# Shared expert weight buffers for routing and experts, and rotary tables made in the mixing

## The edit

One object holds the raw buffer and the first of two pairs of split buffers over routing and experts. SyncE loads the six pieces of the first expert (number 0) in the routing, and GpSimd makes both the high and the low parts there. To make room, the routing keeps two pieces of its transposed embedding rows instead of four, and reuses two buffers for its scan. The first pair of chunks is written out ahead of the loop; in chunk 0 ScalarE's copies for the next expert stand behind each SiLU, and VectorE's subtractions behind the four gated products. Two loads for the second expert go ahead of the first transposes, the other four behind them. Each tile's gather waits only for its own zeroed row buffer. The rotary tables are made in the mixing, by 15 steps on GpSimd spread over five of its steps and two sines on ScalarE. The diff, cut to its core:

```diff
         spare_t = C.y_rows.rearrange("(t p) d -> t p d", p=P)
+        rot.open(m)
...
+            rot.load(nc, sp, A)
...
             steps(sp, step)
+            rot.store(sp)
+            sp.wait_ge(rot.stored, 32)
...
                     wait(pool, xl_done, s - 1)
                     pool.tensor_tensor(rsx[:, i:i + 1], msx[:, i:i + 1], C.minus_half[:], ALU.pow).then_inc(rsx_done, 1)
+                if isinstance(s, int) and s in rot.parts:
+                    for part in rot.parts[s]:
+                        rot.angles(pool, part)
...
             def step(s, r):
+                if isinstance(s, int) and s == NT - RING:
+                    rot.sines(act)
...
+            rot.frequencies(dve)
...
+class ExpertWeights:
+
+
+    def __init__(self, nc, A, layer, stack):
+        m = Mem(nc, f"ew{layer}", stack)
+        self.layer = layer
+        self.raw = m.sb("raw", [P, NCHUNK, WCHUNK])
+        self.hi = [m.sb("w_hi0", [P, NCHUNK * WCHUNK], BF16)]
+        self.lo = [m.sb("w_lo0", [P, NCHUNK * WCHUNK], BF16)]
+        self.raw_loaded = [m.sem(f"raw_loaded{c}") for c in range(NCHUNK)]
+        self.hi_done, self.pool_lo, self.dve_lo = m.sems("hi_done pool_lo dve_lo")
+        halves = "l e (h k p) n -> (l e h) p k n"
+        self.src = [A[n].rearrange(halves, p=P, k=WCHUNK // w)
+                    for n, w in (("w_exp_gate", F), ("w_exp_up", F), ("w_exp_down", D))]
+
+    def other(self, m):
+
+        self.hi.append(m.sb("w_hi1", [P, NCHUNK * WCHUNK], BF16))
+        self.lo.append(m.sb("w_lo1", [P, NCHUNK * WCHUNK], BF16))
+
+    def load(self, sp, c, e):
+
+        part, half = divmod(c, 2)
+        sp.dma_start(self.raw[:, c, :].rearrange("p (k n) -> p k n", k=WCHUNK // (D if part == 2 else F)),
+                     self.src[part][self.layer * 2 * NE + 2 * e + half]).then_inc(self.raw_loaded[c], 16)
...
         one_hot = [m.sb(f"one_hot{c}", [P, NT, NE]) for c in (0, 1)]
         both = m.sb("both", [P, NT, NE])
         total = m.sb("total", [P, NT, NE])
-        scan = [m.sb(f"scan{c}", [P, NT, NE]) for c in (0, 1)]
+        scan = [both, el]
...
         PIECE = 8
+        PIECES = 2
...
             for k in range(KPLE):
                 sp.dma_start(wu_raw[k][:], A["w_ple_up"][layer][k * P:(k + 1) * P, :]).then_inc(wu_ld[k], 16)
-            for i in range(NT // PIECE):
-                sp.dma_start(pT[i][:].rearrange("p t h k n -> p t (h k n)"),
-                             C.pT_rows[i * PIECE:(i + 1) * PIECE].rearrange("t p n -> p t n")).then_inc(pT_ld[i], 16)
+            def pieces(i0, i1):
+                for i in range(i0, i1):
+                    wait(sp, up_mm, 2 * PIECE * (i - PIECES + 1))
+                    sp.dma_start(pT[i % PIECES][:].rearrange("p t h k n -> p t (h k n)"),
+                                 C.pT_rows[i * PIECE:(i + 1) * PIECE].rearrange("t p n -> p t n")).then_inc(pT_ld[i % PIECES], 16)
+
+            pieces(0, PIECES)
+            for c in range(NCHUNK):
+                W.load(sp, c, 0)
             for t in range(NT):
                 sp.wait_ge(up_done, 2 * t + 2)
+                if t % PIECE == PIECE - 1 and t // PIECE + PIECES < NT // PIECE:
+                    pieces(t // PIECE + PIECES, t // PIECE + PIECES + 1)
                 sp.dma_start(up_t[t], up_out[t % UP][:]).then_inc(up_st[t % UP], 16)
             for i in range(UP):
...
                 pool.tensor_tensor(wu[:, 1, k, :], wu_raw[k][:], wu[:, 0, k, :], ALU.subtract).then_inc(wu_lo_done, 1)
+            for c in range(NCHUNK):
+                w = slice(c * WCHUNK, (c + 1) * WCHUNK)
+                pool.wait_ge(W.raw_loaded[c], 16)
+                pool.tensor_copy(W.hi[0][:, w], W.raw[:, c, :]).then_inc(W.hi_done, 1)
+            for c in range(NCHUNK):
+                w = slice(c * WCHUNK, (c + 1) * WCHUNK)
+                pool.wait_ge(W.hi_done, c + 1)
+                pool.tensor_tensor(W.lo[0][:, w], W.raw[:, c, :], W.hi[0][:, w],
+                                   ALU.subtract).then_inc(W.pool_lo if c < POOL_CHUNKS else W.dve_lo, 1)
...
@@ -816,7 +867,9 @@
         def chunks(eng, chunk):
 
             full = eng.value_load(C.full_pairs[0:1, 0:1], min_val=NE // 2 - 1, max_val=MAX_CHUNKS // 2 - 1)
-            with eng.Fori(0, full) as i:
+            for u in (0, 1):
+                chunk(u, u, True, True)
+            with eng.Fori(1, full) as i:
                 for u in (0, 1):
...
-            if rot:
-                rot.load(nc, sp, A)
-            e = table(sp, 2, 0, 0, NE - 1)
-            for c in range(NCHUNK):
-                load(0, c, e)
+            e = table(sp, 2, 1, 0, NE - 1)
+            for c in range(2):
+                wait_split(sp, 0, c)
+                W.load(sp, c, e)
             sp.wait_ge(gathered, 16 * CT)
             turn_x(0)
-            e = table(sp, 2, 1, 0, NE - 1)
-            for c in range(NCHUNK):
+            for c in range(2, NCHUNK):
                 wait_split(sp, 0, c)
-                load(1, c, e)
-            if rot:
-                rot.store(sp)
+                W.load(sp, c, e)
             full = chunks(sp, chunk)
...
 
             def chunk(q, u, follows, refill):
-                if follows:
+                first_chunk = isinstance(q, int) and q == 0
+                if follows and not first_chunk:
                     first = table(act, 0, q, 0, MAX_TILES)
                     act.wait_ge(down_mm, first * 2 + DOWN_OPEN)
                     for c in (4, 5):
@@ -905,17 +949,18 @@
                     act.wait_ge(gate_mm, KF * q + f + 1)
                     act.wait_ge(a_mul, KF * q + f + 1)
                     act.activation(silu[f % 2][:], ps_gate[f % 2][:, 0:CW], ACT.Silu).then_inc(silu_done, 1)
+                    if first_chunk:
+                        hi_part(1, 1, f)
+                if first_chunk:
+                    for c in (4, 5):
+                        hi_part(1, 1, c)
                 if refill:
                     act.wait_ge(up_mm, KF * q + KF)
...
 
-            for c in range(NCHUNK):
-                hi_part(0, 0, c)
-            if rot:
-                rot.sines(act)
-            for c in range(4):
-                hi_part(1, 1, c)
+            act.wait_ge(zeroed, 4)
+            act.sem_inc(zeroed_seen, 1)
             chunks(act, chunk)
...
                 for t in range(CT):
+                    if isinstance(q, int) and q == 0:
+                        pool.wait_ge(row_filled, t + 1)
                     pool.indirect_dma_start(xrow[:, t, :], None, C.hn_rows,
                                             bass.IndirectOffsetOnAxis(ap=token[:, t:t + 1], axis=0),
                                             bounds_check=T - 1, oob_is_err=False).then_inc(gathered, 16)
@@ -940,10 +987,7 @@
...
-            pool.wait_ge(row_filled, CT)
             gather(0)
-            for c in range(POOL_CHUNKS):
-                lo_part(pool, 0, 0, c, pool_lo)
             pool.wait_ge(xT_turned, 16 * table(pool, 0, 1, 1, MAX_TILES + 1))
             pool.sem_inc(turn_seen, 1)
             gather(1)
...
             for t in range(CT):
                 dve.memset(xrow[:, t, :], 0.0).then_inc(row_filled, 1)
+            dve.sem_inc(silu_done, 2)
+            dve.sem_inc(a_mul, 2)
             for i in (0, 1):
-                dve.memset(ps_gate[i][:, 0:CW], 0.0).then_inc(silu_done, 1)
-                dve.memset(ps_up[i][:, 0:CW], 0.0).then_inc(a_mul, 1)
+                dve.memset(ps_gate[i][:, 0:CW], 0.0).then_inc(zeroed, 1)
+                dve.memset(ps_up[i][:, 0:CW], 0.0).then_inc(zeroed, 1)
             dve.sem_inc(y_done, Y_OPEN)
             dve.sem_inc(a_done, A_OPEN)
             dve.sem_inc(y_stored, Y_OPEN)
-
-            if rot:
-                rot.angles(dve)
...
             def chunk(q, u, follows, refill):
                 for f in range(KF):
                     gated(q, f)
-                    if follows and f < NCHUNK - POOL_CHUNKS:
+                    if follows and f < NCHUNK - POOL_CHUNKS and not (isinstance(q, int) and q == 0):
                         lo_part(dve, q + 1, 1 - u, POOL_CHUNKS + f, dve_lo)
+                if isinstance(q, int) and q == 0:
+                    for c in range(POOL_CHUNKS, NCHUNK):
+                        lo_part(dve, 1, 1, c, dve_lo)
                 first = table(dve, 0, q, 0, MAX_TILES)
+                tiles = table(dve, 3, q, 1, CT)
                 dve.wait_ge(y_stored, first * 16 + Y_OPEN)
-                with dve.Fori(0, table(dve, 3, q, 1, CT)) as j:
+                dve.sem_inc(room_seen, 1)
+                with dve.Fori(0, tiles) as j:
                     for n in (0, 1):
                         dve.wait_ge(down_mm, 2 * (first + j) + n + 1 + DOWN_OPEN)
                         dve.tensor_copy(y[:, bass.ds(j, 1), 512 * n:512 * n + 512].rearrange("p o d -> p (o d)"),
                                         ps_y[n][:]).then_inc(y_done, 1)
 
...
-                lo_part(dve, 0, 0, c, dve_lo)
-            if rot:
```

(97 more changed lines are left out.)

17 lines of the change are left out of this document (6 added, 11 removed).

## The program it belongs to

```python
def hierarchical_moe(hn, w_grp, b_grp, w_exp_r, b_exp_r, w_gate, w_up, w_down):
    ...
    gp = jax.nn.softmax(gl, axis=-1)
    pg, gsel = lax.top_k(gp, 1)
    ...
    top_logit, eidx = lax.top_k(el_sel, TOP_K_IN_GROUP)
    gates = pg * jax.nn.softmax(top_logit, axis=-1)
    expert_id = gsel * EXPERTS_PER_GROUP + eidx
    ...
    order = jnp.argsort(flat_e)
    ...
    xs = xt[stok]
    a = jax.nn.silu(lax.ragged_dot(xs, w_gate, group_sizes)) * lax.ragged_dot(xs, w_up, group_sizes)
    y = lax.ragged_dot(a, w_down, group_sizes) * sg[:, None].astype(xs.dtype)
    out = jnp.zeros((T, D), y.dtype).at[stok].add(y)

def rope_tables(positions):
    inv = ROPE_THETA ** (-jnp.arange(0, HEAD_DIM, 2, dtype=jnp.float32) / HEAD_DIM)
    ang = positions.astype(jnp.float32)[..., None] * inv
    return jnp.cos(ang)[:, :, None, :], jnp.sin(ang)[:, :, None, :]

def reference(...):
    ...
        h = h + hierarchical_moe(rmsnorm(h, g_ffn[i]), ...)
        h = per_layer_embedding(h, p[i], g_ple[i], w_ple_gate[i], w_ple_up[i])
    ...
```

## The kernel as it stood

| | value |
|---|---|
| time, median of 3 | 5042.87 us (5032.93 to 5050.52) |
| profiled execution | 5047.73 us |
| its span | 5046.1 us |
| busy PE / DVE / ACT / POOL | 4639.1 / 2871.9 / 2021.1 / 1607.1 us |
| GpSimd's subtraction, 128x2048 | 192 times, 4086 ns each |
| ScalarE's copy, 128x2048 | 384 times, 1900 ns each |
| VectorE's subtraction, 128x2048 | 192 times, 2294 ns each |

### One profiled run, no edit

The page is one execution under the profiler, slowest core; times in us unless marked ns, Lnnn a source line. Parts: engine busy times, 40 slices in busy tenths (PEclk is TensorE's granted clock), DMA queues, the critical chain, the costliest instruction groups (busy, mean ns, idle before and its releaser), DMA issues. The chain is left out here.

```text
span 5046.1 us, 92066 instructions
## 1 busy us (share of the span) xinstructions
PE 4639.1 (92%) x29091; PEld 2960.2 (59%) x29513; DVE 2871.9 (57%) x5911; ACT 2021.1 (40%) x2962; POOL 1607.1 (32%) x1163
## 2 busy tenths in 40 slices
PE   7986999999995899999789999986999999997999
PEld 6954677676664344444356666643776767665444
DVE  5775444444444555555488888874444444443666
ACT  5844443344332222222155555544343344331343
POOL 1103443444340111111033333313444444431332
PEclk9987999999998999999899999998999999998999
DMA  7968898888885666666477777757888889885664
GB/s 234 320 231 286 267 307 286 274 297 263 277 282 173 187 187 192 189 183 185 111 173 178 178 179 178 176 174 256 287 285 278 290 271 300 267 270 168 241 231 168
DMA packets 1153018, 1170.87 MB, mean 232 GB/s; under 512 B 824480, under 2 KB 852128, under 8 KB 1152928
## 3 DMA queue, kind: packets, MB, share of 16 engines
q1 hardware_dynamic: 1106848, 1035.48, 69.0%
q0 software_dynamic: 46080, 134.27, 7.8%
HBM read 738.57 MB, written 270.53 MB: 200 GB/s over the span
## 5 line engine op out<-in xcount | busy, mean ns | idle before, releaser
L837 POOL TENSOR_TENSOR ex_w_lo<-ex_raw,ex_w_hi 128x2048 bf16<-128x2048 f32 x192 | 780.0, 4086 | 1105.3 <-ACT ex_w_hi L896 1105.3
L896 ACT ACTIVATE ex_w_hi<-ex_raw 128x2048 bf16<-128x2048 f32 x384 | 707.1, 1900 | 385.8 <-PE ex_ps_y L112 189.5
L1008 PE MATMUL ex_ps_gate<-ex_xT,ex_w_hi 128*128 128x0 bf16 x2048 | 568.0, 278 | 135.5 <-DMA ex_xT<-ex_xrow 97.3
L1009 PE MATMUL ex_ps_gate<-ex_xT,ex_w_hi 128*128 128x0 bf16 x2048 | 567.8, 277 | 0.0
L1010 PE MATMUL ex_ps_gate<-ex_xT,ex_w_lo 128*128 128x0 bf16 x2048 | 567.7, 277 | 0.0
L1008 PE MATMUL ex_ps_up<-ex_xT,ex_w_hi 128*128 128x0 bf16 x2048 | 558.8, 273 | 0.0
L1009 PE MATMUL ex_ps_up<-ex_xT,ex_w_hi 128*128 128x0 bf16 x2048 | 558.6, 273 | 0.0
L1010 PE MATMUL ex_ps_up<-ex_xT,ex_w_lo 128*128 128x0 bf16 x2048 | 558.4, 273 | 0.0
L988 DVE COPY ex_y<-ex_ps_y 128x512 f32 x324 | 223.9, 691 | 566.8 <-PE ex_ps_y L112 564.4
L972 DVE TENSOR_TENSOR ex_aT<-ex_silu,ex_ps_up 128x384 bf16<-128x384 f32 x256 | 141.7, 553 | 681.2 <-PE ex_ps_up L1010 501.4
L111 PE MATMUL ex_ps_y<-ex_w_lo,ex_aT 128*128 128x512 bf16 x1296 | 492.1, 380 | 8.5
(11 more groups left out here) (353 smaller groups left out, 9571.7 us busy)
## 6 DMA issues: line engine op xcount, KB each, us to landing
ex_raw<-in_w_exp_gate SPq DMA_DIRECT2D x128, 1024.0 KB
ex_raw<-in_w_exp_up SPq DMA_DIRECT2D x128, 1024.0 KB, 11.5
ex_raw<-in_w_exp_down SPq DMA_DIRECT2D x128, 1024.0 KB, 5.8
y_rows<-ex_y SPq DMA_DIRECT2D x162, 512.0 KB, 2.9
up_rows<-rt_up_out SPq DMA_DIRECT2D x64, 512.0 KB, 2.6
cb_hin<-h_mid SPq DMA_DIRECT2D x64, 512.0 KB, 4.1
cb_up_in<-up_rows SPq DMA_DIRECT2D x64, 512.0 KB, 4.7
mix_x<-in_x SPq DMA_DIRECT2D x32, 512.0 KB, 5.3
```

The costliest lines, as they stand in the source:

```text
L837: eng.tensor_tensor(w_lo[u][:, w], raw[:, c, :], w_hi[u][:, w], ALU.subtract).then_inc(lo_done, 1)
L896: act.activation(w_hi[u][:, c * WCHUNK:(c + 1) * WCHUNK], raw[:, c, :], ACT.Copy).then_inc(hi_done, 1)
L1008: pe.matmul(out, hi, x_hi, start=j == 0, stop=False)
L1009: pe.matmul(out, hi, x_lo, start=False, stop=False)
```

## Timing with the edit

The kernel now needs 1.0% more time.

The changed kernel takes 5093.43 us (median of 4 runs, 5089.80 to 5098.68) against 5041.98 us for the kernel before: ratio 1.0103, 95% interval [1.0083, 1.0123]. It is 51 us slower.

What follows compares the result with a forecast made beforehand. TensorE's waits at both expert starts, 93 us in all, were taken as the place to gain: gains 2 x (9 + 11) = 40 us, costs 13 us, net 27 us, giving 5016 us, range 4985 to 5045.

Steps and rivals of the forecast that it cites:

- 8 to 10 us less wait for the transposed rows at each start: At both starts of the experts, TensorE starts 8 to 10 us earlier because the first weights no longer load there.
- about 11 each should go: At both expert starts, SiLU ahead of the copies removes about 11 us each of TensorE's 13.6 and 11.6 us waits.
- 5 us for each routing that reaches TensorE: In each routing, GpSimd's six copies and subtractions disturb VectorE, costing TensorE 5 us.
- 3 us for the rotary steps on GpSimd and the two table loads: In the mixing, rotary steps on GpSimd and two table loads cost 3 us.
- The way to the other side: In each routing, VectorE waits on GpSimd, falling 30 us behind; TensorE follows: 60 us cost, 5063 us; slower chance 0.08.

## Review

### Why the prediction was wrong

The forecast was 5016 us (range 4985 to 5045), 27 us faster, and the kernel became 51 us slower.

**The main cause.** The work was moved away from moments when TensorE stood still into stages in which it keeps TensorE waiting. The mixing lost 21.3 us and the two routings, up to their last up product, 27.5 and 22.1 us, 70.9 us in all, while the two starts of the experts gained 17.7 us. With the rotary steps left out the mixing's last logits came 21.8 us earlier. With the splits alone taken out of the routings their up products took 9.1 and 8.7 us less, and with the loads out too another 11.1 and 10.8 us less; these 39.7 us are most of the 46.7 us that they had grown by. Of the rest, 7.0 us stayed in the up products and 2.3 to 2.9 us ahead of the first one in layer 0 in every run; what causes them stays open. With loads and splits back at the start of the experts, which undoes the gain there too, the kernel took 5076.42 us, 1.0070 of the kernel before instead of 1.0103.

**Right: the start of the experts.** The forecast said 8 to 10 us less wait for the transposed rows at each start, since the gather and the transposes remain. TensorE's longest wait went from 34.4 to 24.2 us and from 33.7 to 26.3 us, so 10.2 and 7.4 less: the size was right within 0.6 us.

**Failed: "about 11 each should go" of the waits for the SiLU.** They went, and the stretch from the first gate to the first down product even shrank by 17.1 and 14.0 us. But the subtractions that VectorE used to do between the gated products now stand together ahead of its output copies (three of them, 10.56 us, since one took 6.16 us beside GpSimd and the others 2.28), and TensorE waits 8.1 us there in each layer; in layer 0 the second chunk also waits 6.3 us for its transposed rows instead of 1.7. The rest of the experts grew by 17.0 and 9.1 us. Of 31.1 us, 26.1 went back. With the old order put back in that chunk, layer 0 from first gate to last down product took 1134.6 us, and 1134.9 to 1137.5 in the five kernels that had the new order; layer 1 took 1147.2 against 1149.3 to 1154.2. So the new order, to which the forecast gave 22 us, was worth nothing, and may have cost some us. A wait that ends earlier is a gain only if what was behind it is not then waited for itself.

**Failed: "5 us for each routing that reaches TensorE".** It measured 27.5 and 22.1 us (24.6 and 22.1 between first and last up product), of which GpSimd's copies and subtractions were 9.1 and 8.7 us. The forecast had the mechanism, GpSimd disturbing VectorE, and sized it too low. It also took TensorE to wait for its lists in the kernel before, where the line that it went by has TensorE busy 39.79 of 40 us beside VectorE's 37.71: TensorE did not wait there, and in the changed kernel it waits 7.9 us. During GpSimd's six subtractions, a VectorE product of 128x32 lasted 4.00 us instead of 0.19, about the length of one subtraction (4.07 us): VectorE did 8 instructions in 26 us, and 58 (not the same ones) in the same window once the splits were taken out. The reciprocal between two such products, with one input, took 0.35 us as before, and a copy out of PSUM 1.22 us as before. The Trainium skill, SBUF — State Buffer, section SBUF: two separate sides, calls the port pair that VectorE and GpSimd share "an exclusive lock, not a bandwidth split": who starts first keeps it for the whole instruction, and a VectorE instruction takes part if it runs in a 2-port mode, or if it has two inputs in SBUF and GpSimd's instruction reads SBUF. By that rule a short product waits for a whole subtraction, and the trace agrees (4.00 us beside subtractions of 4.07).

**Missed altogether: the loads.** The forecast counted the loads only at the experts' start, where they were to be gone. In the routing 6 MB of weights were queued ahead of the first stores of the up products; ScalarE waited 17.0 us in layer 0 for a free one of three output buffers, once 9.8 us at a stretch, and with it TensorE and the exponential that the gates need. With the splits already gone from the routings, taking the loads out as well made those waits fall from 17.3 to 7.1 us and the up products by 11.1 and 10.8 us. The Trainium skill, DMA: Bandwidth & Descriptors, section Queues, rings and completion order, states that each transfer engine takes the descriptors of a ring in order, and the trace agrees: the slowest store of that routing took 13.9 us to land, the median one 2.6.

**Failed: "3 us for the rotary steps on GpSimd and the two table loads".** It measured 21.3 us. GpSimd has much idle time in the mixing (8.15 of 50 us busy from 100 to 150 us in the kernel before), but the forecast overlooked that its two short row scales in each tile lie on the way to the next tile. Two to five rotary steps of 0.8 to 3.7 us stood ahead of such a scale, and with four and five of them the tile took 15.7 and 16.3 us instead of 7.6. Order is not all of it: with one step to a tile behind the scale of the mixed tile, 12.6 of the 21.3 us stayed, and a rotary step then stretched the VectorE instruction beside it from 1.28 to 3.37 us.

**The way to the other side** that the forecast named, VectorE behind in the routings and TensorE with it, did happen, at some 9 us a routing and not 30; the mixing, which the forecast gave 3 us, and the loads, which it left out, made up most of the rest.

### What to carry to other kernels

Idle time of an engine is no room for work as long as short instructions of that engine lie on the critical path: ask how long the gap is between two of them, and which engine's instructions get longer while the moved work runs. A transfer that is moved ahead of its need also moves ahead of whatever is issued behind it; look for the small buffers whose stores then come late. When a wait is taken out of a chunk, follow the work that was hidden in it to its new place before the gain is counted.

### What the runs showed of the hardware

- Beside GpSimd's subtractions of 128x2048 (4.07 us each) VectorE's two-input instructions were held by amounts that do not go with their own size: 128x32 took 4.00 and 3.61 us (alone 0.19), 128x992 took 5.11 us (alone 1.19). A TENSOR_SCALAR of 128x32, with one input, took 1.09 us (alone 0.18), while a reciprocal of that size kept its 0.35 us. In the profile that time counts as VectorE's busy time, so the window looks 17.97 us busy with 8 instructions in it.
- GpSimd's copy of 128x2048 from float32 to bfloat16 took 1.89 us beside VectorE's index searches and 2.27 us on average over the six; its subtraction of the same size took 4.07 us.
- Three subtractions of 128x2048 on GpSimd beside three on VectorE, the same program in two kernels: where GpSimd started first, its own took 12.09 us and VectorE's 17.36; where VectorE started first, its own took 10.55 us and GpSimd's 15.30.
- In the changed routing TensorE waited 7.9 us for the chunk lists between 380 and 396 us. Its mean granted clock in that window was 0.75, between the two levels of 1.2 and 2.4 GHz, with 8.10 us of work in the window; with the splits taken out it was 1.00 with 16.00 us of work in the same window.
